# Block 2's second MLP half interleaved with block 3's projections, memory attention and norms

**Profiler page.** How to read it: one execution, slowest core, us unless ns; L and a number is a source line. 1 busy time by engine, 2 the same in 40 slices (tenths; PEclk the granted TensorE clock), 3 DMA queues, 4 the chain that set the end, 5 groups by cost and what they waited for, 6 DMA issues and landing times.

```text
span 1289.6 us, 18842 instructions; the slowest of 8 cores (1266.3 to 1289.6 us)
## 1 busy us (share of the span) xinstructions
PE 1117.0 (87%) x5552; PEld 522.0 (40%) x5552; DVE 582.2 (45%) x1155; ACT 656.6 (51%) x1418; POOL 111.5 (9%) x131
## 2 busy tenths in 40 slices
PE   2967768978999998989999998989998996769996
PEld 1434424434444443434444443434444442324442
DVE  4365426474542336365452254545324235463302
ACT  2346625655754335666774446586665443252301
POOL 1001000010101100100110100101100000000110
PEclk9989889999999989999999989999999997898998
DMA  9967695649787895929778796829666675747994
GB/s 178 142 164 101 131 136 100 89 63 149 100 123 122 130 249 93 135 37 165 98 104 127 113 224 100 132 33 142 88 99 96 101 109 170 119 67 113 154 157 110
DMA packets 146897, 156.75 MB, mean 122 GB/s; under 512 B 22768, under 2 KB 138736, under 8 KB 146672
## 3 DMA queue, kind: packets, MB, share of 16 engines
q0 software_dynamic: 131184, 121.82, 66.3%
q1 hardware_dynamic: 15616, 33.72, 8.5%
HBM read 268.96 MB, written 8.39 MB: 215 GB/s over the span
## 4 chain that ended last, share of the span: by engine, by line
PE 61%; ACT 13%; issue 9%; DVE 8%; DMA 8%; ACTq 0%; DVEq 0%; POOL 0%; SPq 0%; POOLq 0%
PE bank L560 60%; DMA wsl<-w_out 3%; DMA wsl<-w_in 2%; ACT arena L770 2%; ACT pt L825 2%; ACT junk L856 2%; DMA wsl<-w_ff 1%; ACT rd L833 1%; ACT rd L835 1%; ACT rd L832 1%; PE bank L570 1%; DVE y L1060 1%; DVE xres L1090 1%; DVE xres L1127 1%; DVE arena L952 1%
## 5 line engine op out<-in xcount | busy, mean ns | idle before, releaser
L560 PE MATMUL bank<-actT,wsl 128*128 128x512 bf16 (+1 forms) x1760 | 416.1, 387 | 16.6 <-DMA wsl<-w_ff 5.0
L560 PEld LDWEIGHTS bank<-actT,wsl 128*128 128x128 bf16 x1760 | 174.3, 101 | 218.9 <-issue 40.9
L560 PE MATMUL bank<-wsl,arena 128*128 128x512 bf16 x1024 | 237.4, 385 | 0.1
L560 PE MATMUL bank<-wsl,actT 128*128 128x512 bf16 x800 | 200.3, 402 | 22.3 <-DMA wsl<-w_out 14.7
L825 ACT ACTIVATE pt<-bank,biasI 128x512 bf16<-128x512 f32 (+3 forms) x288 | 166.6, 630 | 63.6 <-PE bank L560 59.9
L1106 DVE TENSOR_TENSOR arena<-f32p 128x512 bf16<-128x512 f32 x128 | 88.3, 691 | 151.1 <-ACT f32p L888 151.0
L560 PEld LDWEIGHTS bank<-wsl,arena 128*128 128x128 bf16 x1024 | 100.2, 99 | 113.9 <-issue 5.4
L825 ACT ACTIVATE pt<-bank,cch 128x512 bf16<-128x512 f32 (+1 forms) x192 | 90.6, 523 | 86.9 <-PE bank L560 86.8
L888 ACT ACTIVATE f32p<-bank 128x512 f32<-128x512 f32 x128 | 76.2, 597 | 113.9 <-PE bank L560 111.2
L560 PEld LDWEIGHTS bank<-wsl,actT 128*128 128x128 bf16 x800 | 80.5, 103 | 124.6 <-issue 48.6
L1152 POOL DMA_DIRECT2D wsl<-w_ff x64 | 56.0, 875 | 577.4 <-PE bank L560 577.4
(11 more groups left out here) (105 smaller groups left out, 1005.7 us busy)
## 6 DMA issues: line engine op xcount, KB each, us to landing
wsl<-w_ff POOLq DMA_DIRECT2D x64, 1024.0 KB, 10.2
wsl<-w_in POOLq DMA_DIRECT2D x21, 1024.0 KB, 10.7
arena<-x SPq DMA_DIRECT2D x16, 512.0 KB, 7.6
xres<-x SPq DMA_DIRECT2D x16, 512.0 KB, 9.7
wsl<-w_out POOLq DMA_DIRECT2D x8, 1024.0 KB, 13.0
wsl<-w_mq POOLq DMA_DIRECT2D x8, 1024.0 KB, 12.1
wsl<-w_mo POOLq DMA_DIRECT2D x8, 1024.0 KB, 9.3
out<-xres SPq DMA_DIRECT2D x16, 512.0 KB, 5.4
```

Of the source, the lines that this page charges most:

```text
L560: inst = eng.matmul(out, lhsT=l, rhs=r, start=(first and i == 0), stop=(last and i == len(pairs) - 1))
```

**Starting point.**

| | before |
|---|---|
| time, median of 3 runs | 1288.15 us (1286.28 to 1294.67) |
| profiled execution: its time / its span | 1291.12 / 1289.6 us |
| TensorE busy | 1117.0 us (87%) |
| ScalarE busy | 656.6 us (51%) |
| VectorE busy | 582.2 us (45%) |
| mean granted TensorE clock, slowest core | 0.954 |
| spans of the 8 cores | 1266.3 to 1289.6 us |

**Task.**

```python
SEQ, D_MODEL, CHUNK, N_MEM = 2048, 1024, 64, 256     # one batch entry per core
h = rmsnorm(x, g_mix_pre); proj = h @ w_in           # fq fk fv f_logit cq ck cv, 8 heads of 64 each
y_fox = forgetting_attention(...)                    # causal, with cumulative log forget-gate bias
y_chk = chunked_relpos_attention(...)                # own chunk of 64 and 8 before, relative-position bias
y = concat(rmsnorm(y_fox, g_fox_out), rmsnorm(y_chk, g_chk_out))
x = x + rmsnorm(y @ w_out, g_mix_post)
h = rmsnorm(x, g_mem_pre)                            # 4 heads of 256 into 256 memory tokens
x = x + rmsnorm(softmax((h @ w_mq) @ k.T / 16) @ v @ w_mo, g_mem_post)
h = rmsnorm(x, g_ff_pre)
x = x + rmsnorm(square(relu(h @ w_ff1)) @ w_ff2, g_ff_post)      # hidden 4096
```

**Modification.** Block 3's attention is dealt out among block 2's front beats and `f1` units alone. The `f2` units of block 2 now go between the last units of that attention's tail, and block 3's output projection, memory attention and norms. `front_beats`, `f1_beats` and `f2_beats` are the former `block_beats`, cut in three. So that both blocks can be under way, block 3's residual rows, two of its gain rows, its temporaries and its transposed activations go to memory that the last attention has given up, and three more weight buffers come from there as well. In the phase `last` the L ring of PSUM banks is 4 to 7 and the MLP's accumulators stay on 0 to 3.

```diff
 NW = 3
 
 BANKS = {"first": {"L": (0, 1), "S": (2, 3, 4, 5)},
-         "middle": {"L": (0, 1, 2, 3), "S": (4, 5), "F": (0, 1, 2, 3)}}
+         "middle": {"L": (0, 1, 2, 3), "S": (4, 5), "F": (0, 1, 2, 3)},
+         "last": {"L": (4, 5, 6, 7), "S": (4, 5), "F": (0, 1, 2, 3)}}
 GROUPS = [("fq", 0), ("fk", 512), ("fv", 1024), ("cq", 1544), ("ck", 2056), ("cv", 2568)]
...
@@ -195,31 +205,36 @@
     for t in range(4):
         seq += [("xa", "mix", 0, t), ("xb", "mix", 0, t), ("tr", "mix", 0, t)]
     tail = []
-    for I in range(-1, NSB):
+    for I in range(-1, NSB - 1):
         J = I + 1
-        slots, later, first = [], [], []
-        if J < NSB:
-            fq, fk, fv = [[("pj", J, name, c) for c in range(4)] for name in ("fq", "fk", "fv")]
-            if J == 0:
-                first = [("fg", J), fq[0], fq[1], ("cs", J), fq[2], fq[3]] + fk[0:2] + [("bi", J)] + fk[2:4] + fv
-            elif J == 1:
-                vv = [("vv", mt, h) for h in range(2) for mt in range(2)]
-                first = [("phase", "middle")] + [u for c in range(4) for u in (fq[c], vv[c])] + [("bi", J)]
-            else:
-                first = [("fg", J), fq[0], fq[1], ("cs", J), fq[2], fq[3], fk[0], fk[1], ("bi", J), fk[2], fk[3]]
-            slots, later = attention(J)
-        beats = [(0.0, [u]) for u in first] + block_beats(I)
-
-        if J == NSB:
-            seq += [u for units in tail for u in units]
-            tail = []
+        fq, fk, fv = [[("pj", J, name, c) for c in range(4)] for name in ("fq", "fk", "fv")]
+        if J == 0:
+            first = [("fg", J), fq[0], fq[1], ("cs", J), fq[2], fq[3]] + fk[0:2] + [("bi", J)] + fk[2:4] + fv
+        elif J == 1:
+            vv = [("vv", mt, h) for h in range(2) for mt in range(2)]
+            first = [("phase", "middle")] + [u for c in range(4) for u in (fq[c], vv[c])] + [("bi", J)]
+        else:
+            first = [("fg", J), fq[0], fq[1], ("cs", J), fq[2], fq[3], fk[0], fk[1], ("bi", J), fk[2], fk[3]]
+        slots, later = attention(J)
+        beats = [(0.0, [u]) for u in first] + front_beats(I)
+        if I >= 0:
+            beats += f1_beats(I) + (f2_beats(I) if J < NSB - 1 else [])
+
         for at, units in zip((1, 2, 6, 8, 10), tail):
             beats[at][1][:0] = units
         head = len(first)
         seq += [u for _, units in beats[:head] for u in units]
         seq += merge(slots, beats[head:])
         tail = [[("fo", I, 3)] if I >= 0 else []] + later
-    return seq + tail[0]
+
+    I = NSB - 1
+    rest = [(1.0, units) for units in tail[1:]]
+    for w, units in front_beats(I):
+        rest.append((0.5 if units[-1][0] == "op" else 1.5 if w == 0.6 else 0.6, units))
+    seq += [("phase", "last")] + merge([(units, 0) for _, units in f2_beats(I - 1)], rest) + tail[0]
+    for _, units in f1_beats(I) + f2_beats(I):
+        seq += units
+    return seq + [("fo", I, 3)]
 
 
...
             phase = u[1]
+            if phase == "last":
+                last_done[6] = last_done[7] = ("dv_nr", (NSB - 1, "chk", 3))
         elif k == "xa":
             xn_no[u[1:]] = len(xn_no)
             signal("ac_xr", u[1:])
...
     loads = []
-    free = [(-1, b, None, 0) for b in range(NW)]
+    done = ("pe_pv", (NSB - 1, "chk", 3) + attn_items(NSB - 1, "chk")[-1])
+    free = [(-1, b, None, 0) for b in range(NW)] + [(at[done], NW + b, done, 0) for b in range(2)]
+    done = ("dv_gd", (NSB - 1, "chk", 3))
+    free.append((at[done], NW + 2, done, 0))
     for key in slabs:
         here, b, end, cnt = min(free)
...
     biasI = sb("biasI", [128, 16, 8], F32)
-    wsl = [sb(f"wsl{i}", [128, 8, 512], BF16) for i in range(NW)]
+    wsl = [sb(f"wsl{i}", [128, 8, 512], BF16)[:] for i in range(NW)]
     xres = sb("xres", [128, 4, D], F32)
     actT = [sb(f"actT{i}", [128, 8, 512], BF16) for i in range(3)]
     f32p = [sb(f"f32p{i}", [128, 512], F32) for i in range(2)]
...
 
-    mem_pt = [[arena[:, 2 * hd + mt, :] for mt in range(2)] for hd in range(4)]
+
+    fv_slots = fv[:].rearrange("p a m e d -> p (a m e d)").rearrange("p (k n) -> p k n", n=512)
+
+    def slots_of(I, slot, cnt):
+        return (fv_slots if I == NSB - 1 else arena)[:, slot:slot + cnt, :].rearrange("p a b -> p (a b)")
+
+    def mem_pt(I, hd, mt):
+        return slots_of(I, 2 * hd + mt, 1)
+
+    def mem_rd(u):
+        return slots_of(u[1], 8 + 2 * tmp_of[u], 2).bitcast(F32)
+
+    def op_tmp(u):
+        return slots_of(u[1], 12 + 2 * tmp_of[u], 2).bitcast(F32)
+
+    def xnp(site, I, t):
+        return slots_of(0 if site == "mix" else I, 20 + 2 * (T["xn_no"][site, I, t] % 2), 2)
 
     def arena_f32(slot, cnt):
         return arena[:, slot:slot + cnt, :].rearrange("p a b -> p (a b)").bitcast(F32)
 
-    mem_rd = [arena_f32(8 + 2 * i, 2) for i in range(2)]
-    op_tmp = [arena_f32(12 + 2 * i, 2) for i in range(4)]
-    xnp = [arena[:, 20 + 2 * i:22 + 2 * i, :].rearrange("p a b -> p (a b)") for i in range(2)]
     xstage = [arena_f32(24 + 4 * i, 4) for i in range(2)]
     pt_first = [arena[:, i, :] for i in range(8)]
     xfirst = [arena_f32(4 * i, 4) for i in range(4)]
+    xres_last = fkT[:].rearrange("p a b -> p (a b)").bitcast(F32).rearrange("p (t q) -> p t q", t=4)
+    gbc_last = ckT[:].rearrange("p a b -> p (a b)").bitcast(F32)[:, 0:D]
+    wsl += [qz[:], cv[:].rearrange("p a m e d -> p (a m e d)")[:, 0:4096].rearrange("p (k n) -> p k n", n=512),
+            y32[:].rearrange("p a b -> p (a b)").bitcast(BF16).rearrange("p (k n) -> p k n", n=512)]
     xresf = xres[:].rearrange("p a b -> p (a b)")
     RT = xresf[:, 2048:4096].rearrange("p (h q) -> p h q", h=8)
 
     hT = [actT[J % 3] for J in range(NSB)]
     memT = actT[2]
     yT = hT
-    h2T = [actT[(I + 2) % 3] for I in range(NSB)]
+    h2T = [actT[(I + 2) % 3] for I in range(NSB - 1)] + [actT[1]]
     qT = hT
...
@@ -500,7 +537,7 @@
     d = {k: es.enter_context(nc.semaphore("d_" + k)) for k in
          ["cbf", "wfg", "cf", "bf", "g_mix", "g_kv", "g_mem", "g_ff", "g_fox", "g_chk", "cch", "gbc", "wcq",
           "RT", "xf0", "xf1", "xf2", "xf3", "mem0", "mem1", "xs0", "xs1", "xr0", "xr1", "xr2", "xr3", "st0", "st1", "st2", "st3",
-          "w0", "w1", "w2"]}
+          "w0", "w1", "w2", "w3", "w4", "w5", "gbc_last"]}
 
     def bank_of(label):
         return bank[T["bank"][label]]
@@ -526,7 +563,15 @@
         w = {"k": w_mk_d, "v": w_mv_d, "out": w_out_d, "q": w_mq_d, "mo": w_mo_d}[kind]
         return wview(w)[:, :, key[-1] * 512:(key[-1] + 1) * 512]
 
-    GBC_NO = {(I, site): 3 * I + i + 1 for I in range(NSB) for i, site in enumerate(("mix", "mem", "ff"))}
+    def gain_row(I, site):
+
+        i = ("mix", "mem", "ff").index(site)
+        if I < NSB - 1:
+            return gbc, d["gbc"], 16 * (3 * I + i + 1)
+        return (gbc, d["gbc"], 16 * (3 * I + 1)) if site == "ff" else (gbc_last, d["gbc_last"], 16 * (i + 1))
+
+    def xr(I, t):
+        return (xres_last if I == NSB - 1 else xres)[:, t, :]
 
     def xs_no(J, t):
...
-            sp.wait_ge(s["dv_pg"], n["dv_pg", (I, "mem", 3, 1)])
-            load_gbc("ff", g_ff_post_d)
+            if I + 1 < NSB:
+                sp.wait_ge(s["dv_pg"], n["dv_pg", (I, "mix", 3, 1)])
+                load_gbc("mem", g_mem_post_d)
+                sp.wait_ge(s["dv_pg"], n["dv_pg", (I, "mem", 3, 1)])
+                load_gbc("ff", g_ff_post_d)
             if I + 2 < NSB:
                 for t in range(2, 4):
                     load_xs(I + 2, t)
+            if I == NSB - 2:
+
+                sp.wait_ge(s["pe_pv"], n["pe_pv", (I + 1, "fox", 3) + attn_items(I + 1, "fox")[-1]])
+                for t in range(4):
+                    load_xr(I + 1, t)
+                sp.wait_ge(s["pe_pv"], n["pe_pv", (I + 1, "chk", 3) + attn_items(I + 1, "chk")[-1]])
+                eng.dma_start(out=gbc_last, in_=bcast_row(g_mix_post_d, D)).then_inc(d["gbc_last"], 16)
+                sp.wait_ge(s["dv_pg"], n["dv_pg", (I + 1, "mix", 3, 1)])
+                eng.dma_start(out=gbc_last, in_=bcast_row(g_mem_post_d, D)).then_inc(d["gbc_last"], 16)
             for t in range(4):
                 rows = slice((4 * I + t) * 128, (4 * I + t + 1) * 128)
                 sp.wait_ge(s["dv_fo"], n["dv_fo", (I, t)])
-                eng.dma_start(out=out_d[rows, :], in_=xres[:, t, :]).then_inc(d[f"st{t}"], 16)
+                eng.dma_start(out=out_d[rows, :], in_=xr(I, t)).then_inc(d[f"st{t}"], 16)
             if I + 1 < NSB:
                 sp.wait_ge(s["dv_fg"], n["dv_fg", (I, 1, 3)])
-                load_gbc("mix", g_mix_post_d)
+                load_gbc("mix", g_mix_post_d) if I + 2 < NSB else load_gbc("ff", g_ff_post_d)
+            if I + 2 < NSB:
                 for t in range(4):
                     sp.wait_ge(d[f"st{t}"], 16 * (I + 1))
-                    eng.dma_start(out=xres[:, t, :], in_=x_d[(4 * I + 4 + t) * 128:(4 * I + 5 + t) * 128, :]).then_inc(d[f"xr{t}"], 16)
+                    load_xr(I + 1, t)
         for t in range(4):
```

(55 more changed lines are left out.)

**Outcome.** Run time went down by 0.63%.

| | before | after |
|---|---|---|
| time, median | 1293.44 us (20 runs) | 1284.4 us (20 runs) |
| ratio after / before | | 0.9937, 95% interval 0.9919 to 0.9955 |
| profiled execution: its time / its span | 1291.12 / 1289.6 us | 1284.35 / 1282.8 us |
| spans of the 8 cores | 1266.3 to 1289.6 us | 1260.4 to 1282.8 us |
| mean granted TensorE clock, slowest core | 0.954 | 0.955 |

What follows compares the result with a forecast made beforehand. It took TensorE as the bound where other work fills it, elsewhere a serial ScalarE and VectorE chain. From 1288 us, less 47 of room, plus 8 lost in attention and 5 in holes, it forecast 1254 us, range 1238 to 1270.

Steps and rivals of the forecast that it cites:

- The room behind attention: End of block 2 and front of block 3: TensorE has 47 us of room for 57 us of moved matmuls, lengthening it about 10 us.
- The loss in attention: Block 3's attention: exponentials stand against less matmul work and ends of head pairs have fewer fillers, giving back 8 us.
- Holes left in the merged stretch: Stretch behind attention: the serial tile chain still leaves some holes and a lower clock, giving back 5 us.
- weights no limit: Merged stretch: 14 slabs in about 115 us, a lower rate than in the tail stage where TensorE was never idle.
- Gain row and residual rows in buffers of their own: Stretch behind attention: loaded early from separate buffers; an 8.75 us gain-row wait stood in its chain; no separate gain given.
- The strongest way to the other side: Attention paced by exponentials and pair ends loses 35 us, interleaved units delay the serial chain 15 us: 1291 us; within 1%: 0.10.

**Why the prediction was right in its direction and wrong in its size.**

**Main cause.** The change makes the kernel only 0.6% faster because block 3's attention is bound by the latency of its own slots once the second MLP half is no longer between them. With the scores one slot ahead of the weighted sums, a slot without a filler (another unit between its scores and their use) goes scores, exponential, mask, weighted sum, next scores, with 0.9 us idle on TensorE. The 31 `f2` units, 55 us of matmuls, that moved out of attention made attention only 30 us shorter, and TensorE's waits for exponentials and masks rose from 12.7 to 35.0 us. Computing the scores two slots ahead and giving them a third PSUM bank, with no work added or removed, brought the changed kernel from 1284 to 1253 us; the longer lead alone, without the third bank, to 1259 us. The same line in the kernel before gave 9 us. At the longer lead the move takes 46 us off attention (286 to 240), so 16 of the 25 us that were missing (55 moved, 30 saved) are latency that the fillers had hidden. ScalarE's throughput isn't the limit: with the longer lead and the third bank it did the same work of the second attention kind in 68 us instead of 88.

**The room behind attention: there, and less of it used than forecast.** The forecast said that TensorE had 47 us of room in the stretch that follows attention, from 74.5 busy us at a clock of 0.83, and that 57 us of matmuls would lengthen it by 10 us and leave 5 us of holes. The merged stretch from the end of attention to block 3's MLP took 127 us where it had taken 104, with 55 us of matmuls added, so 32 of them found room. In its last 107 us TensorE was busy 102.16 us at a clock of 0.96.

**The loss in attention: the step that failed.** The forecast estimated 8 us for attention with fewer fillers; it was 25 (55 moved, 30 saved). That is 17 of the 27 us by which the gain in the profiled executions (7 us) fell short of the 34. It had looked at shares: TensorE idle 15 of 216 us, ScalarE busy 71.1 of 126 us, and so seemingly much slack on ScalarE. Slack in busy time says nothing on latency. What this case shows is that a slot without a filler leaves TensorE idle for 0.9 us. A filler is 8 matmuls of 0.221 us, 1.8 us, and so longer than that gap; 31 of them went. As an estimate, 31 gaps of 0.9 us are 28 us, near to the 22 us by which TensorE's waits for exponentials and masks grew. The Trainium skill ("Perfetto Trace Analysis", Roofline) calls a kernel latency-bound when matmul utilization and HBM utilization are both low. The trace agrees only in part: in the second attention kind the DMA share was 0.45, but TensorE was busy 67.59 of 88 us, and over the whole kernel 86%, which isn't low. Here the latency shows in TensorE's waits, and not in the shares.

**Holes left in the merged stretch: 5 us forecast, about 13 found, the second term that was too small** (127 less 104 is 23 us, 10 were forecast for an even filling). TensorE waited 4.2 us for a weight slab of the output projection and 3.3 us for a ScalarE copy at the seam, the first 20 us behind the last weighted sum, and 3.0 us for a VectorE result of the norms later on. The forecast called weights no limit because 14 slabs in the merged stretch are a lower rate than in block 3's MLP. The share of the DMA engines was not lower: 1.02 and 0.96 in the merged stretch, 0.89 in the MLP behind it. Even so the mean rate is no limit: with that slab loaded 85 us early and others held back by 11 us, 1284 became 1278 us, and the merged stretch ran at a DMA share of 0.98 without a wait of TensorE for a slab. It was the moment of issue: buffers of the last attention come free at its end, three slabs went out within 2 us, and the one that TensorE needed soonest shared the engines with the others.

**Gain row and residual rows in buffers of their own: right in direction, small.** The forecast counted the 8.75 us for which the chain of waits stood at the gain row (block 3's, loaded late in the kernel before) within the room. With the moved units put back in attention, and the buffers and early loads kept, the kernel was at 0.9969 of before, 4 us; the stretch behind attention was 3 us shorter. The chain of waits then ran there through ScalarE's norms and VectorE's adds, and TensorE's waits for the norms were as long as before (21.0 us against 21.7).

**The strongest way to the other side** was attention paced by exponentials and by the ends of head pairs, losing 35 us, with 15 us in the serial chain: 1291 us. In size this is nearer to what happened than the forecast was, 25 and about 13 us. With the kernel before at the 1293 us measured beside it, in place of the 1288 that the forecast started from, 1293 - 47 + 25 + 13 = 1284 us. The reasons were others, though: latency in place of ScalarE's rate, and in the merged stretch in part a slab at the seam, with TensorE busy 102 of the last 107 us.

**What stays open.** Of the 25 us lost in attention TensorE's idle time shows 19 (22.6 to 41.3 us). The other 6 are busy time that did not go away, longer matmuls among it (the median weighted sum of the second attention kind took 326 ns instead of 273); no run takes them apart. At two slots of lead 9 of the 55 us are still missing. It was not tried to leave part of the moved units in attention, and the early slab was not tried without holding others back.

**What to carry to other kernels.**

Before moving matmuls out of a stage, ask what they were hiding there: follow one slot through its engines in the timeline and compare its latency with the work that will still stand between a slot's scores and their use. If that work is less than the latency, give the slot more lead first; here the same move was worth 0.6% with one slot of lead and 2.1% with two. When the buffers of a finished stage become new weight buffers, several come free at nearly one moment, so issue the load that is needed first well ahead of the others.

**What the runs showed of the hardware that was not expected.**

Slabs issued together delayed each other about as their number says, the one needed soonest as well. At the seam of the changed kernel three slabs of 1 MB went out within 2 us. The DMA view of 985 to 1070 us has the landing of the second and third beside that of a slab that went out alone at 1013 us (KB each, median us to landing):

```profile
wsl<-w_out POOLq DMA_DIRECT2D x1, 1024.0 KB, 8.3
qz<-w_out POOLq DMA_DIRECT2D x1, 1024.0 KB, 19.1
cv<-w_ff POOLq DMA_DIRECT2D x1, 1024.0 KB, 23.9
```

The first of the three, in the same view cut to its issue at 1032.6 us:

```profile
wsl<-w_ff POOLq DMA_DIRECT2D x1, 1024.0 KB, 12.6
```

That is 8.3 us alone against 12.6, 19.1 and 23.9 us among three (3 x 8.3 is 25), with two more slabs issued at 1043 and 1046 us, before the last two of the three had landed. The Trainium skill ("Trainium Kernel Development and Optimization", Key Constraints) says that DMAs issued from the SyncE, ScalarE and GpSimd queues all run on the same 16 DMA engines and interleave. The trace shows the sharing within one queue, since all these slabs went out from GpSimd's, with the DMA share at 1.02 in 1033 to 1053 us; no run here shows whether other queues would make a difference.

The granted clock was lower where the gaps were, too. In the second attention kind it was 0.92 of 2.4 GHz in the changed kernel (0.89 to 0.94 over the cores), where TensorE stopped for 0.9 us in many slots, and 1.00 (0.97 to 1.00) in the same units with two slots of lead and three score banks. Closing gaps of less than a microsecond each went along with a higher clock of TensorE. Within the stage the clock doesn't follow the busy time piece by piece: in the changed kernel it was 1.00 in 975 to 990 us, with TensorE busy 10.61 of 15 us, and 0.89 in 990 to 1005 us, with 11.27 busy.

The chain of waits can overstate a transfer. It put 19.05 us down to one slab; TensorE waited 4.2 us for it, and 6 us were gained once it was early and others were held back.
